# Moving the transposes of the scaled keys and the normalisation of the scan output to other places in a chunked RWKV-7 loop

**Trace summary.** How to read it: one execution, slowest core, us unless ns; L and a number is a source line. 1 busy time by engine, 2 the same in 40 slices (tenths; PEclk the granted TensorE clock), 3 DMA queues, 4 the chain that set the end, 5 groups by cost and what they waited for, 6 DMA issues and landing times.

```text
span 1342.8 us, 24507 instructions
## 1 busy us (share of the span) xinstructions
PE 1282.2 (95%) x10385; PEld 1134.8 (85%) x10385; DVE 605.9 (45%) x760; ACT 460.1 (34%) x742; POOL 241.2 (18%) x212
## 2 busy tenths in 40 slices
PE   5999989998699999999999989999899999999998
PEld 5677787888699889998899987877698899888997
DVE  4569735554447442124432457223464422344323
ACT  4455525445244222222222343444332211222222
POOL 6012226323002220002211023000022200122000
PEclk9999999999999999999999999999899999999999
DMA  5223300001142323223232232222123232232321
GB/s 173 92 63 94 94 1 3 2 3 44 40 171 74 115 94 95 94 94 94 94 126 95 64 92 74 64 63 79 55 72 95 94 107 90 85 94 94 111 95 63
DMA packets 102043, 108.98 MB, mean 81 GB/s; under 512 B 1970, under 2 KB 97252, under 8 KB 101956
## 3 DMA queue, kind: packets, MB, share of 16 engines
q1 hardware_dynamic: 101876, 107.45, 25.1%
q0 software_dynamic: 80, 0.26, 0.1%
HBM read 105.60 MB, written 2.10 MB: 80 GB/s over the span
## 4 chain that ended last, share of the span: by engine, by line
PE 84%; DVE 7%; ACT 3%; issue 3%; DVEq 1%; POOL 0%; ACTq 0%; DMA 0%; POOLq 0%
PE ps L426 10%; PE ps L427 10%; PE ps L428 10%; PE ps L461 9%; PE ps L463 9%; PE ps L462 9%; DVE w_lo L1569 2%; PE ps L512 2%; PE ps L513 1%; PE ps L514 1%; PE ps L1004 1%; PE ps L1005 1%; PE ps L1006 1%; PE ps L690 1%; PE ps L960 1%
## 5 line engine op out<-in xcount | busy, mean ns | idle before, releaser
L1569 DVE TENSOR_TENSOR w_lo<-w_raw,w_hi 128x2048 fp32r<-128x2048 f32 (+1 forms) x93 | 212.3, 2282 | 227.7 <-ACT w_hi L1096 223.9
L461 PE MATMUL ps<-w_hi,a_hi 128*128 128x256 f32 x1024 | 286.2, 279 | 1.0 <-DVE w_lo L1569 1.0
L462 PE MATMUL ps<-w_lo,a_hi 128*128 128x256 f32 x1024 | 285.9, 279 | 0.0
L463 PE MATMUL ps<-w_hi,a_lo 128*128 128x256 f32 x1024 | 285.8, 279 | 0.0
L426 PE MATMUL ps<-h_hi,w_hi 128*128 128x512 f32 x608 | 244.8, 403 | 1.8 <-DVE w_lo L1569 1.2
L428 PE MATMUL ps<-h_hi,w_lo 128*128 128x512 f32 x608 | 240.5, 395 | 0.0
L427 PE MATMUL ps<-h_lo,w_hi 128*128 128x512 f32 x608 | 240.4, 395 | 0.0
L1096 ACT ACTIVATE w_hi<-w_raw 128x2048 fp32r<-128x2048 f32 (+1 forms) x90 | 171.2, 1902 | 160.1 <-PE ps L463 138.6
L2307 POOL TENSOR_TENSOR hsq<-tmp 128x512 f32<-128x512 f32 x64 | 101.2, 1582 | 645.7 <-ACT tmp L1100 645.7
L461 PEld LDWEIGHTS ps<-w_hi,a_hi 128*128 128x128 f32 x1024 | 192.4, 188 | 1.6 <-DVE w_lo L1569 1.4
L462 PEld LDWEIGHTS ps<-w_lo,a_hi 128*128 128x128 f32 x1024 | 192.4, 188 | 0.2
(11 more groups left out here) (334 smaller groups left out, 1862.8 us busy)
## 6 DMA issues: line engine op xcount, KB each, us to landing
w_raw<-w_ffn_up_dram SPq DMA_DIRECT2D x16, 1024.0 KB, 5.4
w_raw<-w_ffn_down_dram SPq DMA_DIRECT2D x16, 1024.0 KB, 5.1
w_raw<-w_up_dram SPq DMA_DIRECT2D x16, 1024.0 KB, 5.3
w_raw<-w_down_dram SPq DMA_DIRECT2D x16, 1024.0 KB, 5.1
w_raw<-w_in_first_dram SPq DMA_DIRECT2D x12, 1024.0 KB, 5.3
w_raw<-w_out_dram SPq DMA_DIRECT2D x8, 1024.0 KB, 5.1
xn<-x_dram SPq DMA_DIRECT2D x8, 512.0 KB, 6.5
w_raw<-w_in_dram SPq DMA_DIRECT2D x4, 1024.0 KB, 5.5
```

The lines of the kernel that those rows point to most:

```text
L461: mm(o, hi[:, hb + k, tok], whi, start=first and own and k == ks[0], stop=False, skip_group_check=True)
L462: mm(o, hi[:, hb + k, tok], wlo, start=False, stop=False, skip_group_check=True)
L463: m = mm(o, lo[:, hb + k, tok], whi, start=False, stop=last and k == ks[-1], skip_group_check=True)
L1569: v.tensor_tensor(w_lo[:, g % 2, :, 0:n], w_raw[:, g % 2, :, 0:n], w_hi[:, g % 2, :, 0:n].bitcast(F32), ALU.subtract).then_inc(sm["w_lo_re ...
```

**Old kernel.**

- median of 3 runs: 1344.5 us (1343.8 to 1346.68)
- profiled execution: its own time, its span: 1344.5 us, 1342.8 us
- granted TensorE clock, mean: 0.992
- PE busy: 1282.2 us (95%)
- DVE busy: 605.9 us (45%)
- ACT busy: 460.1 us (34%)
- POOL busy: 241.2 us (18%)
- chain that ended last: PE, DVE, ACT: 84%, 7%, 3%

**Reference program.**

```python
def step(state, inp):                      # RWKV-7, per token and head
    r_t, w_t, k_t, v_t, kk_t, b_t = inp
    sa = jnp.einsum('bhij,bhj->bhi', state, kk_t)
    state = (state * w_t[:, :, None, :] - sa[..., None] * b_t[:, :, None, :]
             + v_t[..., None] * k_t[:, :, None, :])
    y = jnp.einsum('bhij,bhj->bhi', state, r_t)
    return state, y
...
mean = jnp.mean(y, axis=-1, keepdims=True)
var = jnp.mean(jnp.square(y - mean), axis=-1, keepdims=True)
yn = ((y - mean) * lax.rsqrt(var + GN_EPS)).reshape(B, S, D_RWKV)
yn = yn * gn_w.astype(f32) + gn_b.astype(f32)
bonus = jnp.sum(rh * kh * r_k.astype(f32), axis=-1, keepdims=True) * vh
out = (yn + bonus.reshape(B, S, D_RWKV)) * g
```

**Change tried.**

1. `turn_keys(i)`, eight transposes on PE into banks 2 and 3, moves from behind the last `attend` of the block to before it, right behind `turn_values(i + 1)`, with its waits for ScalarE (ACT) to have read out the two banks. In the last block it stands behind `turn_output(i - 1, 2)`, which goes to bank 2 instead of bank 7, and waits for the scaled output to be read from it. The evacuation `turned_keys` on ACT moves with it.
2. On DVE the variance of block i - 1 moves from place 8 to place 7, ahead of the masking of LA. The normalisation of block i - 1, which stood at place 1 of block i + 1 (place 8 of block 3 for i - 1 = 2), stands at place 8 of block i for all blocks, ahead of the masking of KA.
3. For the last block the root is taken on POOL as a power -1/2, as for the others, in place of a square root on ACT and a reciprocal on DVE.
4. The factor 1/64 of the variance moves from the square on ACT to the small operation on DVE that adds the epsilon.

```diff
@@ PE, beside(i, n)
                 if n == 9 and i + 1 < NB:
                     pe.wait_ge(sm["ka_masked"], 2 * i + 4)
                     turn_values(i + 1)
+                    pe.wait_ge(sm["v_ready"], i + 2)
+                    pe.wait_ge(sm["kap_ready"], i + 2)
+                    turn_keys(i)
                 if n == 9 and i + 1 == NB:
-                    turn_output(i - 1, 7)
+                    pe.wait_ge(sm["yc_ready"], i)
+                    turn_output(i - 1, 2)
+                    pe.wait_ge(sm["y_scaled"], i)
+                    turn_keys(i)
...
@@ PE, behind the five levels of block i
                     attend(m + 1)
-                if i + 1 < NB:
-                    pe.wait_ge(sm["v_ready"], i + 2)
-                    pe.wait_ge(sm["kap_ready"], i + 2)
-                else:
-                    pe.wait_ge(sm["yc_ready"], i)
-                turn_keys(i)
...
@@ PE, behind the loop
             out_part(2, 0, HP)
-            pe.wait_ge(sm["y_scaled"], NB - 1)
             out_part(3, 0, HP)
...
@@ ACT
-                af(ysq[:, :, :], yc[:, :, :], ACT.Square, scale=N ** -0.5).then_inc(sm["ysq_ready"], 1)
+                af(ysq[:, :, :], yc[:, :, :], ACT.Square).then_inc(sm["ysq_ready"], 1)
...
                 if n == 9 and i + 1 < NB:
                     turned_values(i + 1)
+                if n == 9:
+                    turned_keys(i)
...
-                turned_keys(i)
...
             output(NB - 1, 2)
-            act.wait_ge(sm["var_ready"], NB)
-            af(yrs[:, :], var[:, :], ACT.Sqrt).then_inc(sm["yrs_ready"], 1)
...
@@ DVE
-                v.tensor_scalar(var[:, :], var[:, :], GN_EPS, None, ALU.add).then_inc(sm["var_ready"], 1)
+                v.tensor_scalar(var[:, :], var[:, :], 1.0 / N, GN_EPS, ALU.mult, ALU.add).then_inc(sm["var_ready"], 1)
...
                 dve.wait_ge(sm["yrs_ready"], i + 1)
-                if i + 1 == NB:
-                    v.reciprocal(yrs[:, :], yrs[:, :])
-                    dve.drain()
...
-                if n == 1 and i > 1:
-                    normalised(i - 2)
+                if n == 7 and i:
+                    variance(i - 1)
                 if n == 7 and i + 1 < NB:
                     masked(i + 1, LA, "la_done", "la_masked")
                 if n == 8 and i:
-                    variance(i - 1)
-                if n == 8 and i + 1 == NB:
                     normalised(i - 1)
                 if n == 8 and i + 1 < NB:
                     masked(i + 1, KA, "ka_done", "ka_masked")
                 if n == 9 and i + 1 < NB:
                     first_inverse(i + 1)
                 if n == 9 and i + 1 == NB:
-                    scaled_output(i - 1, 7)
+                    scaled_output(i - 1, 2)
...
@@ POOL, behind the loop
             shifted_output(NB - 2)
+            root(NB - 1)
             shifted_output(NB - 1)
```

**After the run.**

| | before | after |
|---|---|---|
| median of 4 runs | 1344.51 us (1343.8 to 1346.68) | 1361.63 us (1361.25 to 1362.37) |
| span of the profiled execution | 1342.8 us | 1361.1 us |
| granted TensorE clock, mean | 0.992 | 0.984 |

The account below looks back on a forecast made before the run. It took in-order PE as the bound, nearly always busy or waiting for DVE, ACT or POOL, so new waits pass to the end. 2.75 + 3.4 + 2.4 + 1.4 = 9.95 us, less 1 us, gave 1353.3 us (1348.8 to 1357.0).

Parts of the forecast that it names:

- PE's products were all taken at full clock: Whole loop: the same operations run and nothing else shrinks; the sum holds no term for a lower clock.
- the normalisation was put at 0.65 us: Blocks 1 and 2, DVE: scaling the output ahead of the masking of KA was counted at 0.65 us.
- The root behind the first inverse: Blocks 1 and 2: DVE waits for the root on POOL, delaying KA's masking and `turn_values` by 3.4 and 2.75 us.
- The transposes of the keys lose the cover of the attention step: Blocks 0, 1, 2: `attend` no longer fills ACT's read-out of the values, adding some 0.6, 0.8, 1.0 us: 2.4 us.
- In the last block the transposes wait for the scaled output: Last block: key transposes wait for the scaled output, putting the last solve at about 341.7 instead of 340.32: 1.4 us.
- One us was taken off: Whole sum: 1 us less for place 1 that DVE no longer fills and idle time taking up some shifts.
- The root on POOL at the very end is free: Very end: the root on POOL costs 1.2 us more but ends before PE finishes its output parts, so adds nothing.

**Why the time rose by twice what was predicted.**

The main cause of the 17.1 us is that the normalisation of the block before was put ahead of the masking of KA in the middle of a block, while the root it needs stands on GpSimd (POOL) behind the first inverse, which in turn needs the masked LA. VectorE (DVE) waited 3.76 and 3.60 us for that root in blocks 1 and 2, TensorE (PE) 3.48 and 2.77 us for the masked KA. Swapping the root and the first inverse on POOL, and nothing else, brought the kernel from 1361.6 to 1352.8 us (its ratio to the kernel before from 1.0134 to 1.0057). From the second `double` of block 0 to the product `receive` of the last block, behind the loop, PE took 16.5 us more in the trace after than in the trace before; with the swap it took 7.1 us more, 9.4 us less. Of these, 6.4 us are the waits for KA and some 2.7 us a stretch of low clock behind the first of them. With the normalisation put back to its old places, and the early transposes kept, the kernel took 1351.1 us (ratio 1.0043).

The prediction, 1353.3 us (1348.8 to 1357.0), had the direction and this mechanism, but its 8.8 us (its own sum, 9.95 less 1, gives 8.95) were half of what came. Two terms failed: PE's products were all taken at full clock, which left out 5.3 us, and the normalisation was put at 0.65 us where it took 1.75 us twice. "Late" below is the start of a product after minus its start before. Step by step:

- *The root behind the first inverse makes PE wait for the masked KA in blocks 1 and 2, 3.4 and 2.75 us.* The mechanism was right, the size too small: PE fell back 4.37 us in block 1 and 3.66 in block 2 (there 0.82 by the later masking of LA, 2.84 by that of KA), together 8.0 in place of 6.15. The missing 1.9 us lie in the normalisation: it was put at 0.65 us and took 1.75, twice, which makes 2.2 us, and the rest of the sum was 0.3 us too large. The 0.65 us are its duration in its old place, where POOL is idle beside it; in its new place POOL starts a 1.27 us operation just before. With POOL made to wait until the normalisation was through, it took 0.69 us and PE 2.3 us less over the same stretch. The Trainium skill, page "SBUF — State Buffer", section "Who interferes with whom", states that a DVE instruction with two SBUF inputs contends with a GpSimd instruction that reads SBUF, and that the one issued first keeps the shared port for the whole instruction. This trace agrees: POOL's first operation started at 311.59 us and, at its usual 1.27 us, ended about 312.86 (an estimate, as the row has two operations in one); DVE's started at 311.65 and ended at 313.40. The masking of KA, with one input in PSUM, was not held up by POOL's second operation (1.27 us for both halves).
- *The transposes of the keys lose the cover of the attention step, 2.4 us in blocks 0 to 2.* Right, and a little too large: with this part of the change alone PE fell back 0.28, 0.61 and 0.94 us, 1.8 in all.
- *In the last block the transposes wait for the scaled output, 1.4 us.* The wait was right: the last solve started 1.38 us later than the lateness before it explains. But the step ended there, and the block lost 4.0 us: the solve took 3.67 us instead of 1.96 and the first products behind it were slow as well. The granted clock was 0.50 there, the 1.2 GHz level.
- *The sum took every product at the duration of the trace before.* This is the step that failed most. The clock fell twice in the loop of the kernel after: in block 1 (0.57 from 268 to 276 us, behind 3.5 us in which PE was idle) and in block 3 (0.50 from 355.5 to 359.2 us, behind 2.9 us of idling and a few products). With products that nobody reads put into the new idle times of blocks 1, 2 and 3 the clock stayed at 1.00, the slow products went back to their old durations and the kernel took 1357.7 us. The Trainium skill, page "TensorE: Matmul & The Clock Gate", Part 1, says that "the default state is throttled, and activity releases the throttle"; that run agrees. Block 1 is the clearest place: in the four traces in which PE idled there (2.4 to 3.5 us) the clock was 0.50 behind it, and in the four without this idle time, or with it filled, it stayed at 1.00. In block 2 the same idle time was followed by a fall in two of four traces (behind 1.7 and 2.8 us) and by none in the other two (2.8 us each, the kernel after among them). So that new idle time can bring the clock down is shown; which one will do it is not.
- *One us was taken off, for idle time that would take the shifts up and for the place that DVE no longer fills.* Nearly nothing was taken up: from the start of block 3 to its last `double` the lateness went from 14.03 to 13.86 us.
- *The root on POOL at the very end is free.* Right as far as the traces go: at `receive` of the last block PE was 17.88 us late, and at its last transposes of the normalised output, which need this root, 17.93 us (381.11 against 363.18). No run took this part, or the moved factor 1/64, out alone.

The 16.5 us thus sum up: 8.0 us ahead of the transposed values in blocks 1 and 2, 1.8 and 1.4 us of the transposes' waits, and the rest, 16.5 - 11.2 = 5.3 us, of low clock (2.7 in block 1, 2.6 in block 3), where the run with filled idle times gives about 5.6. Another 1.4 us arose around the start of the loop, ahead of all that was changed, where the clock was low at 190 to 200 us (0.66): PE came into this stretch 1.04 us early and left it 1.40 us late. The same low stretch appeared in the run in which POOL waits for the normalisation (PE was 3.0 us late behind it), and in none of the other six traces. Why it arises is open, and so is how much of it the median of the timed runs holds: 16.5 + 1.4 + 0.4 us make the 18.3 us of the two spans, while the medians are 17.1 us apart. The profiled execution took 1362.8 us at a mean clock of 0.984, the timed ones 1361.25 to 1362.37 us at 0.986 to 0.988, which fits with most of them not having it, but does not show it.

**What to carry to other kernels.**

Before an operation is moved ahead on one in-order engine, look where its operand stands in the order of the engine that makes it: here it was a small root queued behind two large operations that themselves waited for the work that had been pushed back. Take the duration of a moved operation not from its old place but with its new neighbours, above all with a GpSimd operation beside a VectorE one that reads two inputs from SBUF. And where new idle time of TensorE adds up to some microseconds, price the products behind it at half the clock as a case of its own; here that was about a third of what the loop lost.

**What the runs showed of the hardware that was not expected.**

- A DVE tensor_tensor with both inputs in SBUF, 128x512, took 1.75 us beside a POOL operation that had started 0.06 us before, and 0.69 us with POOL idle. The POOL operations took 2.94 us for two in that case, 2.51 in the trace before.
- The granted clock fell without any long idle time as well: with the early transposes alone, PE's idle gaps ahead of the last update of block 3 were 0.89 and 0.98 us with products of 1.15 us between them, and that update took 1.98 us in place of 1.15. The kernel before has the same gaps and products there and kept its clock at 1.00, so that the gaps alone do not decide it.
- With POOL waiting for the normalisation, 1.73 us of idling in block 2 were followed by products at 0.50; in the kernel after, 2.77 us at the same place were not.
- The root of 128x8 numbers as a power took 1.65 us on POOL, more than a product of two 128x512 tensors there (1.27 us).
